# Moving the high weight pieces of a two-block transformer by 64-byte lines, by kind of stage

## What was changed

`w_hi` becomes one flat tile in which the slots stand 2112 elements (33 times 4 lines of 64 bytes) apart, and it begins 3 lines behind its old place. A piece of a column stage lies at the start of its slot, which is 3 lines past a multiple of 4 lines from `h`, or one short of the next; a piece of any other stage lies one line further, at such a multiple (distance zero, counted modulo 4 lines). The few tables `csil`, `stat`, `small_m` and `small_b` go into the gaps between the slots. What lies behind `w_hi` moves: `ada`, `acc`, `fold`, `sel`, `par` and `mods` by 13 lines, the tiles from `gain` to `nt` by 11, and the work area by 4. No instruction, size, wait or transfer changes.

```diff
@@ -121,6 +121,7 @@
 FOLD_UNITS = 6
 BLOCK = 32
 LINE = 16
+HSTEP = PIECE + 4 * LINE
 
 
 PCOL, _n = {}, 0
...
@@ -182,6 +183,22 @@
             cursor[0] += (int(np.prod(shape[1:])) + LINE - 1) // LINE * LINE
             return at_(name, shape, o, dt)
 
+        def high_slot(q):
+
+            return q % HSLOTS * HSTEP + (0 if STAGE_OF[q][0] in COLUMNS else LINE)
+
+        def raw_(q, n):
+
+            return raw[:, q % SLOTS, 0:n]
+
+        def lo_(q, n):
+
+            return w_lo[:, q % SLOTS, 0:n]
+
+        def hi_(q, n):
+
+            return w_hi[:, high_slot(q):high_slot(q) + n]
+
         def sem(name):
             return ctx.enter_context(nc.semaphore(name))
 
...
@@ -192,14 +209,21 @@
         o_raw = cursor[0]
         raw = sb("raw", [P, SLOTS, PIECE])
         w_lo = at_("w_lo", [P, SLOTS, PIECE], o_raw, F32R)
-        w_hi = sb("w_hi", [P, HSLOTS, PIECE], F32R)
+        o_gap = cursor[0]
+        cursor[0] += 3 * LINE
+        o_hi = cursor[0]
+        w_hi = sb("w_hi", [P, 2 * HSTEP + PIECE + LINE], F32R)
+        cursor[0] += LINE
+        csil = at_("csil", [P, 2, KC], o_gap)
+        small_m = [at_("small_m0", [P, 2, 4, 2], o_gap + 2 * LINE), at_("small_m1", [P, 2, 4, 2], o_hi + PIECE + 3 * LINE)]
+        stat = [at_(f"stat{j}", [P, 32], o_hi + j * HSTEP + PIECE + LINE) for j in range(2)]
+        small_b = at_("small_b", [P, 2, 4, 2], o_hi + HSTEP + PIECE + 3 * LINE)
         ada = sb("ada", [P, ASLOTS, APIECE])
         acc = sb("acc", [P, UCOLS])
         fold = sb("fold", [P, FOLD_UNITS, UCOLS // BLOCK])
         sel = sb("sel", [P, 2 * P - BLOCK])
         par = sb("par", [P, NPAR])
         mods = sb("mods", [P, 12 * KC])
-        csil = sb("csil", [P, 2, KC])
         gain = sb("gain", [P, 5, KC])
         ident = sb("ident", [P, P])
         ones = sb("ones", [P, P])
...
@@ -209,9 +233,6 @@
         sqt = sb("sqt", [P, 2, T])
         o_nt = cursor[0]
         nt = sb("nt", [P, 4, T])
-        stat = sb("stat", [P, 2, 32])
-        small_b = sb("small_b", [P, 2, 4, 2])
-        small_m = sb("small_m", [P, 4, 4, 2])
         o_work = cursor[0]
 
         def work(name, shape, offset, dt=F32):
...
@@ -517,7 +538,7 @@
                 if q >= SLOTS:
                     sp.wait_ge(piece_done, q - SLOTS + 1)
                 src = a["w_in"][q] if stage in W_IN else a[stage][j]
-                sp.dma_start(raw[:, q % SLOTS, 0:elems(q)], src).then_inc(slot_full[q % SLOTS], 16)
+                sp.dma_start(raw_(q, elems(q)), src).then_inc(slot_full[q % SLOTS], 16)
 
             for p in range(FIRST_PIECES):
                 if p >= 8:
...
@@ -571,7 +592,7 @@
                     if late is not None:
                         late()
                     pe.wait_ge(lo_ready, q + 1)
-                    wh, wl = (halves(w[:, s, 0:count * P], count) for w, s in ((w_hi, q % HSLOTS), (w_lo, q % SLOTS)))
+                    wh, wl = (halves(w(q, count * P), count) for w in (hi_, lo_))
                     for n_, k in enumerate(order or range(count)):
                         if need is not None and kc % 4 == 0:
                             need(kc // 4)
...
@@ -606,7 +627,7 @@
                 for part in range(parts):
                     q = piece(stage, parts * blk + part)
                     pe.wait_ge(lo_ready, q + 1)
-                    wh, wl = (halves(w[:, s, :], 4) for w, s in ((w_hi, q % HSLOTS), (w_lo, q % SLOTS)))
+                    wh, wl = (halves(w(q, PIECE), 4) for w in (hi_, lo_))
                     for tt in range(TT):
                         dst = ring[(n + tt) % 3]
                         if part == 0 and n + tt >= 3:
...
@@ -1115,7 +1136,7 @@
                     act.wait_ge(piece_done, q - HSLOTS + 1)
                 n = elems(q)
                 act.wait_ge(slot_full[q % SLOTS], (q // SLOTS + 1) * 16)
-                act.activation(w_hi[:, q % HSLOTS, 0:n], raw[:, q % SLOTS, 0:n], ACT.Copy).then_inc(hi_ready, 1)
+                act.activation(hi_(q, n), raw_(q, n), ACT.Copy).then_inc(hi_ready, 1)
 
             def load_ada(p):
 
...
@@ -1583,7 +1604,7 @@
 
                 dve.wait_ge(hi_ready, q + 1)
                 n = elems(q)
-                tt_(w_lo[:, q % SLOTS, 0:n], raw[:, q % SLOTS, 0:n], whole(w_hi[:, q % HSLOTS, 0:n]),
+                tt_(lo_(q, n), raw_(q, n), whole(hi_(q, n)),
                     ALU.subtract).then_inc(lo_ready, 1)
 
             def add_ada(p):
...
```

More of the change, by code:

```diff
@@ L596, in column_pair @@
                         dst = ring[(n + c) % 3]
-                        wh, wl = (halves(w[:, s, :], KC) for w, s in ((w_hi, (q + c) % HSLOTS), (w_lo, (q + c) % SLOTS)))
+                        wh, wl = (halves(w(q + c, PIECE), KC) for w in (hi_, lo_))
                         pe.matmul(dst[:, :], wh[:, kc, :], hl, start=(kc == 0), stop=False, skip_group_check=True)
@@ L718, in column_part @@
                 pe.wait_ge(lo_ready, c + 1)
-                wh, wl = halves(w_hi[:, c, :], KC), halves(w_lo[:, c, :], KC)
+                wh, wl = halves(hi_(c, PIECE), KC), halves(lo_(c, PIECE), KC)
                 for kc in range(4 * q, 4 * q + 4):
@@ L1011, in project @@
                 A, B, q = bank_a[hn % HBANKS], px[hn % HBANKS], piece("heads", hn)
-                wh, wl = (halves(w[:, s, 0:4 * HEADW], 4) for w, s in ((w_hi, q % HSLOTS), (w_lo, q % SLOTS)))
+                wh, wl = (halves(w(q, 4 * HEADW), 4) for w in (hi_, lo_))
                 for kc in kcs:
@@ L1395, in _ @@
                     act.activation(v_sgu[:, tt, blk * WCOLS:(blk + 1) * WCOLS], bank("sgu_v", TT * blk + tt)[:, :], ACT.Gelu,
-                                   accum_out=stat[:, tt, blk:blk + 1]).then_inc(freed("sgu_v", TT * blk + tt)[0], 1)
+                                   accum_out=stat[tt][:, blk:blk + 1]).then_inc(freed("sgu_v", TT * blk + tt)[0], 1)
             act.wait_ge(h_ready, 3 * KC)
@@ L1421, in _ @@
                         sq = act.activation(stmp[:, r, :], v_sgu[:, tt, part * 512:(part + 1) * 512], ACT.Square,
-                                            accum_out=stat[:, tt, part + 16:part + 17])
+                                            accum_out=stat[tt][:, part + 16:part + 17])
                     sq.then_inc(v_sq, 1)
@@ L1427, in _ @@
                         act.wait_ge(v_var, tt + 1)
-                        act.activation(stat[:, tt, 28:29], stat[:, tt, 27:28], ACT.Sqrt).then_inc(v_std, 1)
+                        act.activation(stat[tt][:, 28:29], stat[tt][:, 27:28], ACT.Sqrt).then_inc(v_std, 1)
                 if c >= 19 and c % 2:
@@ L1466, in row_squares @@
                     act.activation(junk[:, :], bank(stage, TT * blk + tt)[:, :], ACT.Square,
-                                   accum_out=stat[:, tt, blk:blk + 1]).then_inc(y_sq, 1)
+                                   accum_out=stat[tt][:, blk:blk + 1]).then_inc(y_sq, 1)
                     if blk == TOKENS[stage] - 1:
                         act.wait_ge(y_ms, first // 4 + tt + 1)
-                        act.activation(stat[:, tt, 6:7], stat[:, tt, 5:6], ACT.Sqrt).then_inc(y_std, 1)
+                        act.activation(stat[tt][:, 6:7], stat[tt][:, 5:6], ACT.Sqrt).then_inc(y_std, 1)
             for j in range(NPIECES["sgu_out"]):
@@ L1477, in _ @@
                     y_high(SC - 1)
-                    act.activation(stat[:, 0, 10:11], ones[:, 0:1], ACT.Sqrt)
+                    act.activation(stat[0][:, 10:11], ones[:, 0:1], ACT.Sqrt)
                 if j % 8 == 7:
@@ L1545, in exponents @@
                     keys = P * (tt + 1)
-                    ex = act.activation(pr[j][:, lo:lo + keys], pr[j][:, lo:lo + keys], ACT.Exp, bias=small_m[:, j, 1, tt:tt + 1],
-                                        accum_out=small_m[:, j, 2, tt:tt + 1])
+                    ex = act.activation(pr[j][:, lo:lo + keys], pr[j][:, lo:lo + keys], ACT.Exp, bias=small_m[j // 2][:, j % 2, 1, tt:tt + 1],
+                                        accum_out=small_m[j // 2][:, j % 2, 2, tt:tt + 1])
                 ex.then_inc(m_exp, 1)
@@ L1567, in _ @@
                     begin("mla_out", s - MH)
-            act.activation(stat[:, 0, 11:12], ones[:, 0:1], ACT.Sqrt)
+            act.activation(stat[0][:, 11:12], ones[:, 0:1], ACT.Sqrt)
             for blk in range(TOKENS["mla_out"]):
@@ L1974, in _ @@
             for tt in range(TT):
-                chain.link(dve.tensor_reduce(stat[:, tt, 24:25], stat[:, tt, 0:8], AX.X, ALU.add))
-                chain.link(ts_(stat[:, tt, 25:26], stat[:, tt, 24:25], -1.0 / SGU_W, None, ALU.mult))
-                ts_(v_sgu[:, tt, :], v_sgu[:, tt, :], stat[:, tt, 25:26], None, ALU.add).then_inc(v_mean, 1)
+                chain.link(dve.tensor_reduce(stat[tt][:, 24:25], stat[tt][:, 0:8], AX.X, ALU.add))
+                chain.link(ts_(stat[tt][:, 25:26], stat[tt][:, 24:25], -1.0 / SGU_W, None, ALU.mult))
+                ts_(v_sgu[:, tt, :], v_sgu[:, tt, :], stat[tt][:, 25:26], None, ALU.add).then_inc(v_mean, 1)
             def mixed_group(g):
@@ L1996, in _ @@
```

(26 more changed lines are left out.)

## The program it belongs to

```python
def first_block(x, c, ...):
    mod = silu(c) @ w_ada + b_ada                      # 6 x 2048 modulation values
    h = modulate(rms_norm(x, g_norm1), sh1, sc1)
    qa, ka, va, oa, gates, qb, kb, vb = split(h @ w_in)
    h_a = mlstm_bidirectional(...) * g_head_a * sigmoid(oa)     # 4 heads of 256
    h_b = neighborhood_attention(qb, kb, vb, rpb)               # 8 heads of 128
    x = x + ga1 * (concat([h_a, h_b]) @ w_out)
    h = modulate(rms_norm(x, g_norm2), sh2, sc2)
    x = x + ga2 * conv_glu(h, w_up, conv_w, conv_b, w_down)     # inner width 5632
    return rms_norm(x, g_final)

def second_block(x, c, ...):
    # layer 0: spatial gating; layer 1: latent attention with 16 heads
    u, v, z = split(h @ sgu_w_in)                      # each 4096 wide
    y = gelu(u) * mix(layer_norm(gelu(v))) * silu(z)
    x = x + gate * rms_norm(y @ sgu_w_out, post_g)
    cq, ckv, k_rope, z = split(h @ mla_w_in)
    q, kv = rms_norm(cq) @ w_uq, rms_norm(ckv) @ w_ukv
    y = chunk_causal_attention(...) * silu(z)
    x = x + gate * rms_norm(y @ mla_w_out, post_g)
```

## Where the time went without the edit

| | |
|---|---|
| time, median of 3 runs | 2428.86 us (2425.67 to 2437.82) |
| time of the profiled execution | 2425.75 us |
| its span | 2424.0 us |
| mean granted TensorE clock | 0.993 |
| PE busy | 2381.9 us (98%), 13036 matmuls |
| PEld busy (weight loads, beside the matmuls) | 2038.7 us (84%) |
| DVE busy | 1873.8 us (77%) |
| ACT busy | 1117.2 us (46%) |
| DMA | 620.24 MB, mean 256 GB/s |

### Profiler output for the unedited kernel

One profiled execution on the slowest core, in us unless ns is written; L12 is line 12 of the kernel. 1 busy time (PEld: TensorE's weight loads), 2 busy tenths in 40 slices (PEclk: granted clock), 3 DMA queues, 4 the chain that ended last, 5 costly groups with the idle time before them and its releaser, 6 DMA issues.

```text
span 2424.0 us, 31737 instructions
## 1 busy us (share of the span) xinstructions
PE 2381.9 (98%) x13036; PEld 2038.7 (84%) x13036; DVE 1873.8 (77%) x2053; ACT 1117.2 (46%) x1383; POOL 0.2 (0%) x4
## 2 busy tenths in 40 slices
PE   5899999999999999999999999999999999999999
PEld 3688888888888888888888888888888888888987
DVE  6888888898888787777888778778777667684754
ACT  2243445535544334544445445634555334455542
POOL 0000000000000000000000000000000000000000
PEclk8899999999999999999999999999999999999999
DMA  9989786695777688666685889766777774664343
GB/s 396 364 332 343 272 289 229 231 326 191 271 260 260 226 289 300 243 241 240 234 273 187 316 326 324 261 238 230 257 266 260 282 274 153 252 224 149 127 162 139
DMA packets 119009, 620.24 MB, mean 256 GB/s; under 512 B 13392, under 2 KB 14672, under 8 KB 76112
## 3 DMA queue, kind: packets, MB, share of 16 engines
q1 hardware_dynamic: 70560, 446.45, 51.9%
q10 hardware_dynamic: 48304, 171.76, 19.6%
HBM read 616.06 MB, written 2.10 MB: 255 GB/s over the span
## 4 chain that ended last, share of the span: by engine, by line
PE 92%; DVE 4%; DMA 2%; ACT 0%; issue 0%; SPq 0%; DVEq 0%; ACTq 0%
PE pm L580 27%; PE pm L581 14%; PE ps L580 14%; PE ps L581 7%; PE pm L619 5%; PE pm L621 5%; PE pm L620 5%; PE ps L619 2%; PE ps L621 2%; PE ps L620 2%; DVE acc_first L1648 2%; DMA e<-in_ada 1%; DMA ada<-in_ada 1%; DVE w_lo L1586 1%; PE px L905 1%; PE px L792 1%
## 5 line engine op out<-in xcount | busy, mean ns | idle before, releaser
L1586 DVE TENSOR_TENSOR w_lo<-raw,w_hi 128x2048 fp32r<-128x2048 f32 (+2 forms) x412 | 892.0, 2165 | 351.7 <-ACT w_hi L1118 350.2
L1118 ACT ACTIVATE w_hi<-raw 128x2048 fp32r<-128x2048 f32 (+2 forms) x412 | 746.9, 1813 | 474.9 <-DMA raw<-in_w_down 129.5
L580 PE MATMUL pm<-h,w_hi 128*128 128x512 f32 x2318 | 818.0, 397 | 0.6 <-DVE ka L1637 0.5
L581 PE MATMUL pm<-h,w_lo 128*128 128x256 f32 x2318 | 646.9, 279 | 0.0
L580 PEld LDWEIGHTS pm<-h,w_hi 128*128 128x128 f32 x2318 | 434.9, 188 | 105.6 <-issue 2.9
L581 PEld LDWEIGHTS pm<-h,w_lo 128*128 128x128 f32 x2318 | 436.8, 188 | 0.2
L580 PE MATMUL ps<-h,w_hi 128*128 128x512 f32 x1186 | 419.2, 396 | 0.1
L1598 DVE SCALAR_TENSOR_TENSOR acc<-ada,csil,acc 128x1024 f32<-128x1024 f32 x300 | 383.9, 1280 | 1.5
L581 PE MATMUL ps<-h,w_lo 128*128 128x256 f32 x1186 | 331.0, 279 | 0.0
L580 PEld LDWEIGHTS ps<-h,w_hi 128*128 128x128 f32 x1186 | 222.5, 188 | 53.0 <-issue 1.1
L581 PEld LDWEIGHTS ps<-h,w_lo 128*128 128x128 f32 x1186 | 223.5, 188 | 0.1
(11 more groups left out here) (434 smaller groups left out, 3025.5 us busy)
## 6 DMA issues: line engine op xcount, KB each, us to landing
ada<-in_ada ACTq DMA_DIRECT2D x320, 512.0 KB, 5.5
raw<-in_w_up SPq DMA_DIRECT2D x88, 1024.0 KB, 4.9
raw<-in_w_in SPq DMA_DIRECT2D x56, 1024.0 KB, 6.2
raw<-in_w_down SPq DMA_DIRECT2D x64, 704.0 KB, 5.4
raw<-in_sgu_v SPq DMA_DIRECT2D x32, 1024.0 KB, 6.5
raw<-in_sgu_u SPq DMA_DIRECT2D x32, 1024.0 KB, 5.8
raw<-in_sgu_z SPq DMA_DIRECT2D x32, 1024.0 KB, 5.2
raw<-in_sgu_out SPq DMA_DIRECT2D x32, 1024.0 KB, 5.0
```

The costliest lines, as they stand in the source:

```text
L580: pe.matmul(dst[:, :], wh[:, k, :], hl, start=(kc == 0), stop=False, skip_group_check=True)
L581: mm = pe.matmul(dst[:, 0:T], wl[:, k, :], hi, start=False, stop=last, skip_group_check=True)
L1118: act.activation(w_hi[:, q % HSLOTS, 0:n], raw[:, q % SLOTS, 0:n], ACT.Copy).then_inc(hi_ready, 1)
L1586: tt_(w_lo[:, q % SLOTS, 0:n], raw[:, q % SLOTS, 0:n], whole(w_hi[:, q % HSLOTS, 0:n]), ALU.subtract).then_inc(lo_ready, 1)
```

## Timing with the edit

New time over old: 0.9882, so faster.

| | before | after |
|---|---|---|
| time, median (4 runs each) | 2428.47 us (2425.67 to 2437.82) | 2401.31 us (2397.16 to 2405.90) |
| ratio | | 0.9882, 95% interval 0.985 to 0.9914 |
| span of the profiled execution | 2424.0 us | 2395.3 us |
| PE busy | 2381.9 us | 2353.4 us |
| DVE busy | 1873.8 us | 1873.6 us |

What follows compares the result with a forecast made beforehand. TensorE was taken to bound the kernel. Of at most 47 us on the 256-column matmuls of 4300 pairs, a third, 16 us, was expected, all else unchanged: 2413 us, range 2378 to 2438.

Steps and rivals of the forecast that it cites:

- TensorE bounds the kernel, and the change touches only how weight loads and column reads share SBUF: Whole kernel: waits put 92% of the span on PE; only addresses move, so only a high piece's load beside h reads changes.
- About 4300 pairs on the two matmul lines of the column helper: Lines L580 and L581: 62% of 2424 us, 1503 us, at 0.35 us a pair, gives about 4300 pairs.
- Faster, 16 us, to 2413 us: Column pairs: a third of the possible 47 us, about 4 ns a pair; chance of over 0.5% faster 0.50.
- The gain is on the 256-column line, at most 11 ns; the excess of the 512-column line goes with the unmoved low piece and stays: L581 takes 118 ns against 107, so at most 47 us to gain; L580's 231 ns against 213 stays.
- At full clock 256 columns stream in 107 ns, 512 in 213: Column matmuls at 2.4 GHz: the floor of 107 ns for L581 and 213 for L580, from which their excess was counted.
- Token-major stages keep 0.23 us per matmul: Token-major stages: both operands keep their relative place, so 512 columns should still take 0.23 us.
- The strongest way to the other side: the displaced load collides, 5 ns more a pair, 2450 us: Column stages: the common place was good, the moved high load collides with h reads; chance of slower 0.17.

## Review

### Why the gain came, and what of the prediction held

**The main cause.** In a column stage TensorE multiplies by the high weights (512 moving columns) and by the low weights (256), and reads the next weights from SBUF while the columns stream. The pair of matmuls runs in one of a few fixed average periods, and the addresses of high and low pieces relative to the moving operand, in 64-byte lines, decide which ones are found. With both at distance zero the periods are 346.7 and 353.3 ns; with the high ones one line short and the low ones at zero they are 340 and 350 ns, and 3496 of 4252 pairs stand at 340 to 342. That is 7.5 ns for each of 3516 pairs that read `h`, 26 us of the 28.7 us between the spans. With the high pieces of column stages put back to distance zero and everything else left as changed, the kernel took 2435.6 us against 2435.0 us for the kernel before on the same chip: without that displacement nothing is left of the gain, and the tiles that moved beside it give none by themselves. The mix of periods adds to it: two traces with all pieces at distance zero had 349.1 and 351.5 ns a pair on average, so that 28.7 us is what these two traces differ by and not a constant. That the distance counts modulo four lines fits the changed kernel: the three slots of its high pieces stand 132 lines apart, 4 modulo 8, and a stretch of 1120 pairs keeps 340 ns through the pieces in all three.

**"TensorE bounds the kernel, and the change touches only how weight loads and column reads share SBUF": right as far as runs can tell.** PE's busy time fell by 28.5 us, VectorE's stayed (1873.8 and 1873.6 us), and the granted clock is 1.00 in the stretches of both. The Trainium skill's page "SBUF — State Buffer" lists, under "A bandwidth-pool intuition that's wrong (but worth ruling out)", a second, independent read port of TensorE for weight loads; by that rule the relative address would cost nothing. The runs differ: with nothing but addresses changed a pair took from 340 to 353.3 ns on average, so where the weights lie does bear on the time, and the measurement decides.

**"About 4300 pairs on the two matmul lines of the column helper": right.** There are 4304 on these lines, and 4416 with the pairs of two other lines that work alike; 4311 of them ran undisturbed in the kernel before.

**"Faster, 16 us, to 2413 us": right in direction, low by 11 us.** The term that was mis-sized is the gain per pair: 4 ns was taken, a third of an upper bound and no more than a guess; 6.9 ns came (30.4 us over 4416 pairs). The direction was luck in part: no reason was given why one line short should be better than another place, and of the three displaced places of the high pieces that were run only this one gained. The range also ended at 2438 us, below the 2450 us that the prediction itself gave for a collision.

**"The gain is on the 256-column line, at most 11 ns; the excess of the 512-column line goes with the unmoved low piece and stays": wrong.** For pairs that read `h` the distance from a high matmul's start to the low one's fell from 233.4 to 227.8 ns, and the other from 116.1 to 114.1 ns. Almost three quarters of the gain lie on the line where nothing was expected. The reasoning took each load for a matter between itself and the matmul that it runs beside. The runs show that the two can't be taken apart: moving only `h` against the kernel before, so that the high pieces had their new distance from it but the low ones were one line short too, gave 352.8 ns a pair that reads `h` and 2448.9 us, slower than before (about 10 us of that lie in the token-major stages); moving only `glu`, the moving operand of the w_down stages, in the changed kernel, so that high and low pieces kept their distance to one another but both lost their place against it, put its pairs from 340 or 350 to 346.7 ns. Neither the high pieces' distance from `h` alone nor their distance from the low pieces alone gives the gain.

**"At full clock 256 columns stream in 107 ns, 512 in 213": not reached in this kernel.** The lowest period of any stretch of any run was 340 ns a pair, 113 ns per 256 columns, and token-major matmuls have the same rate before and after (227 ns per 512). Down to that the room was 349.4 - 340 = 9 ns for a pair that reads `h`, on both lines together, of which the change took 7.5. The Trainium skill's page "TensorE: Matmul & The Clock Gate" gives in "Back-to-back issue gap" N / 2.4 + 2.5 ns for an isolated matmul; as an estimate by that page a pair would be 215.8 + 109.2 = 325 ns, which no pair of a column stage reached in any run.

**"Token-major stages keep 0.23 us per matmul": right**, 226.8 ns for high and 227.0 for low pieces after. With their high pieces one line short as well, they took 232.7 and 237.7 ns, and the kernel 2423.1 us, 0.9953 of the kernel before instead of 0.9882. The best place of token-major stages is thus not that of column stages, and the change gains in full only since it gives each its own.

**"The strongest way to the other side: the displaced load collides, 5 ns more a pair, 2450 us": it did not happen.** With all high pieces two lines short the pair took 352.0 ns throughout (2441.5 us), one line past zero 350 or 353.3 ns, 350.9 on average (2443.6 us). Both kernels are slower than the one before, but mostly by their token-major stages (5 and 15 us): the column pairs take what they took with everything at distance zero, 349.1 and 351.5 ns in two traces. Of the four places of the high pieces, with the low ones at zero, only one line short makes 340 ns common.

**What stays open.** What picks the period after a wait was not found: in the changed kernel a stretch of the first w_up stage stood at 340 ns until TensorE paused for some 0.1 us at 700.2 us, and the next stood at 350 ns over 287 pairs. The 756 pairs at 350 ns cost 7.6 us. Each kernel has one trace, so how far the mix of periods changes from one execution to the next is not known; the kernel before took from 2424.3 to 2439.0 us on one chip. Of the sixteen pairs of places (of the high and of the low pieces, modulo four lines), six were measured; a better one may exist. The displacement was not run with all else as before, and what it is in the reads of SBUF that makes these periods no run shows.

### What to carry to other kernels

When TensorE is busy without a gap and a matmul repeats a few per cent above the best rate that the same trace shows elsewhere (here 349 ns for the 768 columns of a pair against 340, which is what the token-major stages' 227 ns per 512 columns comes to), look at where its weights and its moving operand lie relative to one another in SBUF, in 64-byte lines modulo four, and try the places; it costs no instruction. Test each kind of stage by itself, as the best place of one (one line short, weights stationary) was a loss in the other (weights moving: 5.9 to 10.7 ns a matmul), and move one tile at a time. Measure the period of undisturbed stretches in the trace as well as the time, since the mix of periods moves the time by several microseconds with no change of the cause.

### What the runs showed of the hardware

- A pair of float32r matmuls of 512 and 256 columns, with a weight load each, repeats at a fixed average of 340, 346.7, 348.6, 350, 352 or 353.3 ns, through piece and stage borders. It changed after waits of TensorE, and at the border of two stages only where their moving operands lie at different places (346.7 to 340 ns with `glu` moved). VectorE's, ScalarE's and the DMA's work beside it makes no difference that can be seen: in the kernel before, the starts of 1351 pairs in a row lie within 3 ns of a line of 346.67 ns a pair.
- The addresses that decide it count in single 64-byte lines: one line for the high pieces is worth 7.5 ns for a pair that reads `h`, 26 us here.
- The two matmul patterns want different places: distance zero is the best of those tried for moving weights (227 ns per 512 columns; with the high pieces displaced, their own matmuls took 230.4 to 232.7 ns, and those of the low pieces 226.0 to 237.7). For stationary weights one line short is the best of those tried; the other places of the high pieces had 349.1 to 352.0 ns a pair on average, too close to be ranked by one trace each.
